# Encoder block with a 64-expert mixer on one core: early rows added in other rounds of the last body, late shared products ahead of late row pairs, first gate and up products ahead of the first slot product

### What does this kernel compute?

```python
def moe_ffn(x, ...):                       # 64 experts of width 256, each token takes 8
    ...                                    # gates: top 8 scores of a token, normalised, x 2.5
    def expert(acc, xs):
        wg, wu, wd, g = xs
        h = jax.nn.silu(t @ wg) * (t @ wu)
        return acc + g[:, None] * (h @ wd), None
    routed, _ = lax.scan(expert, jnp.zeros_like(t), (w_e_gate, w_e_up, w_e_down, gates.T))
    shared = (jax.nn.silu(t @ w_s_gate) * (t @ w_s_up)) @ w_s_down
    return (routed + shared).reshape(B, S, D)
...
h = layer_norm(ALPHA * h + ffn, ln2_g[l], ln2_b[l])
```

### Which lines change?

In the first body the second shared tile's add (`shared_y(1)`) stands directly behind the first, ahead of the work on the gates, and TensorE runs `gate_up` of round 0 ahead of `slots_of` of round 0; `indices(0, 0)` and `placed(2, 2, 0)` move into the body, and `slots_of` of round 3 into the loop of `gate_up` of round 1. In the last body one pair of rows is added in round 3 (three before), two in round 4 (two), one in round 5 (one), and tile 2's pairs behind the body; SyncE reads tile 3's first pairs ahead of tile 2's second. Behind the last body `late_h` and rows 4 and 5 of tiles 0 and 1 stand ahead of the pair 6 of tile 0, rows 4 of tiles 2 and 3 behind it, and rows 5 of tiles 2 and 3 are added by TensorE and not by VectorE. The centred rows are written to places of their own.

```diff
+        z_at = [at(start, DM) for start in (28672, 6144 + 2048, 28672, 6144)]
...
             sp.wait_ge(S["early_v"], 1)
             load_rows(2, 0)
-            sp.wait_ge(S["early_v"], 2)
-            load_rows(2, 2)
             sp.wait_ge(S["gu_m"], 4 * i_end + 20)
             load_rows(3, 0)
             load_rows(3, 2)
+            sp.wait_ge(S["early_v"], 2)
+            load_rows(2, 2)
...
                 if first:
+                    indices(0, 0)
+                    placed(2, 2, 0)
                     hidden(0, 0, 0, True)
...
                     if last and r == 3:
-                        for key in ((0, 0), (0, 2), (1, 0)):
-                            add_rows(*key)
+                        add_rows(0, 0)
                     if last and r == 4:
-                        for key in ((1, 2), (2, 0)):
-                            add_rows(*key)
+                        add_rows(0, 2)
+                        add_rows(1, 0)
                     if last and r == 5:
-                        add_rows(2, 2)
+                        add_rows(1, 2)
...
             shared_y(0)
+            shared_y(1)
             for c in range(1, MAXC):
                 ins = positions(c)
...
             link(v.tensor_scalar(column(5), R[7], -1.0, None, ALU.add))
-            shared_y(1)
             link(v.tensor_tensor(R[5], R[5], column(6), ALU.subtract))
             link(v.tensor_copy(column(7), R[5]))
             v.tensor_tensor(column(8), R[5], column(7), ALU.subtract).then_inc(S["meta_v"], 1)
-            indices(0, 0)
-            placed(2, 2, 0)
...
+            add_rows(2, 0)
+            add_rows(2, 2)
             dve.wait_ge(S["late_m"], 1)
...
             add_rows(0, 4)
+            late_h(2)
             add_rows(1, 4)
-            late_h(2)
-            add_rows(2, 4)
-            add_rows(3, 4)
             add_rows(0, 5)
+            add_rows(1, 5)
+            late_h(3)
             add_rows(0, 6)
             less_mean(0)
             centred(0)
-            add_rows(1, 5)
-            late_h(3)
+            add_rows(2, 4)
             finished(0)
             add_rows(1, 6)
             less_mean(1)
             centred(1)
-            add_rows(2, 5)
+            add_rows(3, 4)
             finished(1)
-            add_rows(3, 5)
             with_sums(2)
...
-            def gate_up(i, r, n, early=False):
+            def gate_up(i, r, n, early=False, ahead=None):
...
                 for k in range(KD):
+                    if ahead is not None and k == 2:
+                        slots_of(ahead, ahead, 0)
                     for c in range(4):
...
                 if first:
+                    gate_up(0, 0, 0, True)
                     slots_of(0, 0, 0, True)
-                    gate_up(0, 0, 0, True)
+                    rows_t(1, 1, 0)
                     slots_of(1, 1, 0)
-                    rows_t(1, 1, 0)
-                    slots_of(2, 2, 0)
                     rows_t(2, 2, 0)
                     hidden_t(0, 0, True)
-                    slots_of(3, 3, 0)
-                    gate_up(1, 1, 0, True)
+                    slots_of(2, 2, 0)
+                    gate_up(1, 1, 0, True, 3)
                     slots_of(4, 4, 0)
...
-                pe.wait_ge(S[f"y_ld{t}6"], 16)
-                for j in range(2):
+                for k, j in ((5, 0), (6, 0), (6, 1)):
+                    pe.wait_ge(S[f"y_ld{t}{k}"], 16)
                     for half in range(2):
-                        last = m(ps[:, TAIL_BANKS[t][half], :], ident[:], y_in[t, 6][:, j, half * 512:(half + 1) * 512],
+                        last = m(ps[:, TAIL_BANKS[t][half], :], ident[:], y_in[t, k][:, j, half * 512:(half + 1) * 512],
                                  start=False, stop=j == 1)
```

More of the change, by code:

```diff
@@ L1414, in centred @@
                     dve.wait_ge(S["ld_ln2"], 32)
-                link(v.scalar_tensor_tensor(y_in[t, 0][:, 0], acc[:, t], nmean[:, t:t + 1], ln2_g, ALU.add, ALU.mult))
+                link(v.scalar_tensor_tensor(z_at[t], acc[:, t], nmean[:, t:t + 1], ln2_g, ALU.add, ALU.mult))
             def finished(t):
@@ L1422, in finished @@
                     cols = slice(half * 512, (half + 1) * 512)
-                    v.scalar_tensor_tensor(acc[:, t, cols], y_in[t, 0][:, 0, cols], rs[:, t:t + 1], ln2_b[:, cols],
+                    v.scalar_tensor_tensor(acc[:, t, cols], z_at[t][:, cols], rs[:, t:t + 1], ln2_b[:, cols],
                                            ALU.mult, ALU.add).then_inc(S["fin_h"], 1)
             add_rows(0, 4)
+            late_h(2)
             add_rows(1, 4)
-            late_h(2)
-            add_rows(2, 4)
-            add_rows(3, 4)
             add_rows(0, 5)
+            add_rows(1, 5)
+            late_h(3)
             add_rows(0, 6)
```

### What does the profiler show before the change?

The page is one execution under the profiler, slowest core; times in us unless marked ns, Lnnn a source line. Parts: engine busy times, 40 slices in busy tenths (PEclk is TensorE's granted clock), DMA queues, the critical chain, the costliest instruction groups (busy, mean ns, idle before and its releaser), DMA issues.

```text
span 1031.0 us, 17360 instructions
## 1 busy us (share of the span) xinstructions
PE 956.0 (93%) x6750; PEld 425.0 (41%) x6750; DVE 373.6 (36%) x953; ACT 235.0 (23%) x469; POOL 134.2 (13%) x152
## 2 busy tenths in 40 slices
PE   6999897989999979999999998998998999998676
PEld 3444376765446523333334333333333333332132
DVE  1057899334364752211222211111111111211487
ACT  1224611154242202211112211111111111121012
POOL 3000321100000111111111211111111111110000
PEclk9999899898999989999999999999998999998898
DMA  8014123015102947999999999999999999999882
GB/s 287 3 41 164 41 82 123 1 62 206 70 1 78 371 166 293 414 383 405 416 392 413 405 403 395 375 399 390 380 401 376 377 398 412 385 402 415 311 343 85
DMA packets 60809, 285.15 MB, mean 277 GB/s; under 512 B 9920, under 2 KB 20416, under 8 KB 33888
## 3 DMA queue, kind: packets, MB, share of 16 engines
q1 hardware_dynamic: 46656, 250.90, 61.5%
q0 software_dynamic: 14112, 33.68, 8.6%
HBM read 271.96 MB, written 29.36 MB: 292 GB/s over the span
## 4 chain that ended last, share of the span: by engine, by line
PE 66%; DMA 16%; DVE 14%; issue 2%; ACT 1%; SPq 1%; DVEq 0%; POOLq 0%; ACTq 0%
PE ps L1783 27%; PE ps L1806 13%; DMA arena<-in_w_e_up 10%; PE ps L1637 5%; PE ps L1470 5%; PE ps L1771 4%; DMA arena<-y_rows 4%; DVE arena L1012 3%; DVE top L1010 3%; PE ps L1555 2%; DMA arena<-in_w_in 1%; PE ps L1607 1%; DVE arena L1329 1%; PE ps L1686 1%; PE ps L1627 1%
## 5 line engine op out<-in xcount | busy, mean ns | idle before, releaser
L1783 PE MATMUL ps<-arena 128*32 128x512 f32 x3072 | 352.7, 612 | 15.6 <-DMA arena<-in_w_e_up 15.5
L682 ACT ACTIVATE arena<-ps 128x512 f32<-128x512 f32 (+4 forms) x259 | 139.2, 575 | 314.6 <-PE ps L1806 147.5
L1783 PEld LDWEIGHTS ps<-arena 128*32 128x32 f32 x3072 | 96.6, 113 | 230.2 <-issue 212.8
L1806 PE MATMUL ps<-arena 128*32 128x512 f32 x1536 | 173.6, 592 | 0.0
L1277 DVE SCALAR_TENSOR_TENSOR arena<-ps,slot_v,arena 128x256 f32<-128x256 f32 x48 | 23.2, 484 | 314.4 <-ACT arena L876 314.4
L653 POOL DMA_INDIRECT y_rows<-arena,idx_s x48 | 48.8, 1017 | 481.5 <-DVE arena L1284 481.5
L1806 PEld LDWEIGHTS ps<-arena 128*32 128x32 f32 x1536 | 49.4, 110 | 114.1 <-issue 114.0
L876 ACT ACTIVATE arena<-ps 128x256 f32<-128x256 f32 x48 | 18.4, 384 | 325.0 <-PE ps L1783 325.0
L1470 PE MATMUL ps<-arena 128*128 128x512 f32 x176 | 81.6, 621 | 8.1 <-DMA arena<-in_w_in 4.2
L1284 DVE COPY arena<-ps 128x512 f32<-128x512 f32 x48 | 33.2, 691 | 119.1 <-PE ps L1806 119.1
L1771 PEld LDWEIGHTS ps<-ident,arena 128*128 128x128 f32 x384 | 47.1, 195 | 45.3 <-issue 38.3
(11 more groups left out here) (266 smaller groups left out, 736.4 us busy)
## 6 DMA issues: line engine op xcount, KB each, us to landing
arena<-in_w_e_gate SPq DMA_DIRECT2D x64, 1024.0 KB, 9.7
arena<-in_w_e_up SPq DMA_DIRECT2D x64, 1024.0 KB, 21.3
arena<-in_w_e_down SPq DMA_DIRECT2D x64, 1024.0 KB, 21.9
arena<-y_rows SPq DMA_DIRECT2D x12, 1024.0 KB, 17.6
arena<-in_w_in SPq DMA_DIRECT2D x8, 1024.0 KB, 5.3
arena<-in_w_out SPq DMA_DIRECT2D x2, 2048.0 KB, 9.8
arena<-y_rows SPq DMA_DIRECT2D x8, 512.0 KB, 8.6
arena<-in_x SPq DMA_DIRECT2D x4, 512.0 KB, 5.4
```

The lines of the kernel that those rows point to most:

```text
L682: return a.activation(o, i, ACT.Copy)
L1783: last = m(ps[c * QUAD:(c + 1) * QUAD, 2 + i2(r), :], xgT[:, i2(r), k * P + c * QUAD:k * P + (c + 1) * QUAD], w[:, :, k], start=k == 0, st ...
L1806: last = m(ps[c * QUAD:(c + 1) * QUAD, 5 + half, :], heT_x[:, i2(r), k * P + c * QUAD:k * P + (c + 1) * QUAD], w[:, k, half * 512:(half + ...
```

### How fast was the old version?

| what | before |
|---|---|
| time, median of 3 | 1033.28 us |
| profiled execution: its time, its span | 1032.75, 1031.0 us |
| granted TensorE clock, mean | 0.959 |
| TensorE matmuls busy | 956.0 us (93%) |
| VectorE busy | 373.6 us (36%) |
| ScalarE busy | 235.0 us (23%) |
| DMA moved | 285.15 MB, mean 277 GB/s |
| chain that ended last | TensorE 66%, DMA 16%, VectorE 14% |

### What was expected?

Two stretches outside the loop carry the change; between them TensorE and the weight loads are nearly full. 3 + 7.7 + 3.9 + 1.7 = 16 us takes 1033.3 to 1017, called 1018 for late loads, range 1010 to 1027.

### Did it help?

Change in run time: -0.68%.

| what | before | after |
|---|---|---|
| time, median of 5 | 1030.03 us (1028.33 to 1033.94) | 1024.68 us (1023.33 to 1025.06) |
| ratio to before | | 0.9932, 95% interval 0.9906 to 0.9958 |
| profiled execution: its time, its span | 1032.75, 1031.0 us | 1024.96, 1023.2 us |
| granted TensorE clock, mean | 0.959 | 0.966 |
| TensorE, VectorE busy | 956.0, 373.6 us | 957.1, 371.5 us |

The ratio is worth 7.0 us of 1030, by its interval 4.3 to 9.7. It is estimated from all executions and is not the quotient of the two medians, which is 0.9948 (5.4 us) and lies in the same interval. The bytes and the products are the same; only their order moved.

What follows compares the result with a forecast made beforehand.

Steps and rivals of the forecast that it cites:

- Start: First body: the second shared add directly behind the first lets TensorE's row transposes start 3.4 us earlier; counted as 3 us.
- TensorE's stall in the last body: Last body: one pair added before the hidden rows instead of three removes the 8.7 us idle and slower products, 11.2 us.
- The last pairs land at 992 and not at 999.7: Behind the last body: the earlier last scatter lets the first of the last pairs land sooner despite queued reads, 7.7 us.
- ScalarE's root no longer waited for: Behind the last pairs: VectorE's wait for the root disappears as a late tile's product comes ahead of them, 3.9 us.
- Rows taken off VectorE: Behind the last pairs: two single-row adds of 1.24 us go to TensorE, less what is put in, about 1.7 us.
- The counter-argument: At the end: earlier reads delay last scatter and later reads, TensorE's row adds hold last two tiles; 1037 us, slower 0.03.

### Why the predicted gain was twice too large, and where it held

The forecast was 1018 us, 15 less than the 1033.3 known then, with a range of 1010 to 1027. Measured were 1024.7 us and a ratio of 0.9932, 7.0 us. The direction and the range held, the range with some luck: 0.9932 of the 1033.3 known then would be 1026.3, just inside it, and the kernel before has since measured 1030.0. Of the four terms of the sum (3, 7.7, 3.9 and 1.7 us) the second failed, and of the last two together about half reached the end (2.7 of 5.6 us).

**The main cause of the outcome.** Two gains: 4.4 us (ratio 0.9957) from the start, measured with that part alone, and 2.6 us (0.9975) from the last body and behind it, measured with that part alone. The second is small because the row reads that bring every token's expert results back already nearly fill the DMA engines in that stretch. TensorE's gain there mostly makes the reads wait longer: the last scatter goes out 11.3 us sooner, and the last rows are taken up 1.1 us sooner. With the eight early pair reads cut to half their bytes and nothing else changed, the same kernel took 1012.1 us, 0.9827 of before and 10.8 us less. With the same cut the new order of the last body was worth 9.0 us (4 either way) instead of 2.6.

**Start: forecast 3 us, held.** The sentence was that the transposes start 3.4 us earlier and that most of it stays. Counted from the router's product they start 3.6 us earlier and the products of round 1 of the first body 4.1 us, and on average about 3.4 of that stayed through the loop, in which the DMA engines are 97 to 100% busy behind its first 76 us and TensorE waits now and then for weights. The loop could have swallowed it and did not. The likely reason is the one the prediction gave, that the weights' slots come free earlier too: the load that follows round 0 of the first body is issued 26.9 us behind the router's product and not 31.0, which is the same 4.1 us.

**TensorE's stall in the last body: forecast 11.2 us, held.** Its 8.68 us of waiting for VectorE's hidden rows are gone and the products of the last round take 7.07 us and not 9.56. The last scatter is issued 11.3 us sooner, counted from a mark ahead of all this, the start of the last body's products of round 3.

**The last pairs land at 992 and not at 999.7, 7.7 us: this step failed.** The last pairs are rows 6 and 7 of every token, the last that are read. The prediction said that the reads ahead fill the queue, and still let two thirds of the scatter's gain through. Counted from the same mark, VectorE takes up the first of them 66.7 us behind it where it was 67.8: 1.1 us. This read was issued 13.7 us sooner in the span, and took 16.1 us to land where it had taken 7.5. The twelve last reads took a median of 18.3 us from issue to landing, 14.4 at the least. With the old last body behind the new start it was 9.3 and 4.3:

```profile
L481 SPq DMA_DIRECT2D arena<-y_rows x12: 319/432/634, 968.0 to 984.9; - x12
...
DMA to landing us min/median/max: 4.3/9.3/13.4
```

What had to be read from the trace of before was how much slack the DMA engines had in the stretch. It is in the windows view. First before, then after, 47 and 46 us up to the last pairs; the last two numbers are the DMA engines' busy share and GB/s:

```profile
953.00:1000.00 47.00, 37.25 (x218) 13.89 (x210) 26.77 (x29) 6.43 (x14) 3.60 (x3) 0.89 0.84 320
```

```profile
949.00:995.00 46.00, 34.47 (x209) 13.95 (x202) 26.80 (x29) 6.05 (x13) 3.16 (x3) 0.93 0.95 365
```

Before, 16% of 47 us were free, 7.5 us, while the bytes to be moved stay the same. That is 0.2 us less than the 7.7 put down, so the term asked for every free moment, and the row warned of it without giving the 1.1 us. After, 5% of 46 us, 2.3 us, are still free: 5.2 us were filled. They went to other reads: 365 GB/s over 46 us are 16.8 MB, 320 over 47 are 15.0, so 1.8 MB more have been moved when the first last pair is taken up, which is 4.3 us at the 420 GB/s of the fullest stretches (an estimate). These are most likely parts of the other last pairs, which are not needed first.

Two things in the traces say where the rest went. The first is the DMA engines' uneven end. In the changed kernel they are full up to about 992 us, and then, while the last pairs land one by one from 994.6 to 1002, their mean share is only 0.25, the work of four of 16 engines; before it was 0.99 over the same 8 us, counted from shortly before the first landing. Spread over all engines, what is left at 992.5 (a share of 0.25 for 9 us) would be 2.3 us of work, an estimate, and the last pair would be there near 995 and not at 1002. I read this so: some engines had fallen behind the others, and a read is there only when the last engine has brought its part. The traces have the mean of the engines only, so this is argued. The kernel with the new last body alone shows the same (0.24). With the old last body it does not appear (0.99), and with the early reads at half size for 3 us only. In these two the engines had some slack shortly before (a share of 0.67 over 12 us and of 0.69 over 7), in the changed kernel hardly any (0.97 over 22 us). Whether such slack is what lets the late engines catch up was not tested, and what makes them late stays open.

The second is VectorE. It waited 8.07 us for the second pair of tile 2, a read that took 21.6 us, and then worked without a gap for 15 us, up to 994.4. It waited only 0.25 us more for the first of the last pairs. Had that pair landed sooner, VectorE would hardly have taken it up sooner. Both paths begin with reads in the backlog, and both went when the early reads were halved: no wait for tile 2's pair, and the last pairs taken up 57.6 us behind the mark.

Scatters suffered much less than the reads. From 924 us on they took a median of 8.4 us before and 8.7 after; the last one took 6.6 us before and 8.1 after. The Trainium skill, "DMA: Bandwidth & Descriptors", section "Queues, rings and completion order", says that each DMA engine takes turns between the queue rows it has work for, packet by packet. These numbers agree, since scatters go through the software queue and reads through the hardware one, and by that rule a read waits behind all reads ahead of it and a scatter does not.

**ScalarE's root no longer waited for, 3.9 us: held.** VectorE's wait for the root is 0.41 us where it was 3.94. The late tile's product comes ahead of the last pairs, and ScalarE is free for the squares. Between the mean and the root stands a table load, which now runs while VectorE adds:

```profile
998.63 1.28 ACT L929 ACT_TABLE_LOAD   x1
```

The Trainium skill, "ScalarE: Activation LUTs", section "What ACT_TABLE_LOAD costs", gives about 1.28 us for the load itself, and the trace agrees.

**Rows taken off VectorE, 1.7 us: given back.** VectorE does have less to do behind the last pairs: 21.9 us busy and not 23.7 (the prediction's 28 us of work there is the whole stretch of 31.2 us without most of its waiting, and no term of the sum). But a wait of 2.62 us for TensorE's sums of tile 3 came up there. TensorE could begin its late chain, the down products of the shared expert for tiles 2 and 3 and the row adds behind them, only at 994.5 us, when VectorE had made the last hidden rows, and took 19.8 us for it. VectorE in turn was late because it had waited 8.07 us for tile 2's second pair. So the stretch behind the last pairs shrank by 2.7 us instead of 5.6. With the early reads at half size it shrank by 5.6 us (31.8 to 26.2), as the two terms had it. Making the late hidden rows of tiles 2 and 3 12.5 and 7.4 us sooner with all reads at full size, counted from the mark, did not cure it: that kernel took 0.9918 of before, the wait for tile 3's sums was still 2.07 us, and TensorE waited 5.89 us for the last pair of tile 2.

**The counter-argument** was that reads issued earlier delay the reads behind them and TensorE's added rows hold the last tiles, for 1037 us. Most of its mechanism is what happened: the reads behind were delayed, and TensorE's sums of tile 3 were waited for. The last scatter was not: it went 11.3 us sooner and took 1.5 us longer. Its size was wrong: it took back gains but added nothing.

### What carries over to other kernels?

Before a stall on a compute engine is priced, look at the DMA share of the stretch that it delays. If the engines there are 84% busy and the bytes stay the same, what is free (here 7.5 us of 47) is the most that the end can be expected to win, however much earlier the compute is done; here it was 1.1 us. Look also at the share while the last reads land: here it was low, which no full queue explains. Two parts of a change that act far apart are best timed apart: here the small move at the start measured 4.4 us and the rebuilt end 2.6. And a wait that is removed behind such a stretch tends to come up again under another engine's name, so look at what releases each of the engines there before counting both.

### What did the runs show of the hardware?

- The issue of a read on SyncE's queue is not always cheap. With many reads outstanding it took up to 2.89 us, median 1.04 over the last twelve, where it took 0.43 with the old last body. So SyncE, which issues these reads in order, was itself held by the backlog.
- Scatters on the software queue took a median of 8.4 us before and 8.7 after, while the median of the twelve last reads went from 9.6 to 18.3 us.
- The DMA engines need not finish a backlog together: in the changed kernel the last pairs landed over 7 us while the mean share was 0.25 (105 GB/s), where before it was 0.99 (413 GB/s).
- After its idle 8.68 us TensorE ran a set of 64 products in 9.56 us, and in 7.07 when it had not been idle; the granted clock was 0.66 in the 15 us from 960 on, a mean of its levels of 1.2 and 2.4 GHz, and 1.00 (2.4 GHz) in the changed kernel's round.
